# A two-layer streaming encoder on one core: the extra expert part fourth in order, and input norms taken by a product with a diagonal

## The chip, the core and the metric

The kernel runs on one core of a Trainium2 chip. TensorE (PE) multiplies out of SBUF into PSUM, which has eight banks of 512 float32 columns per partition; ScalarE (ACT) and VectorE (DVE) read PSUM and SBUF; GpSimd (POOL) works in SBUF; SyncE (SP), and here ACT and POOL too, issue DMA transfers from HBM. The engines run their own instruction streams and meet at semaphores. The metric is the time of one execution in device microseconds (us); lower is better.

## The reference, cut to what matters

```python
def reference(x, mix_norm, moe_norm, ev_w_in, ev_w_out, ...):      # x: 1 x 256 x 1024, float32
    for layer in range(2):
        h = rms_norm(x, mix_norm[layer])                 # x / sqrt(mean(x*x) + eps) * gain
        mix = even_layer_mixer(h, ...) if layer == 0 else odd_layer_mixer(h, ...)
        x = x + mix                                      # both mixers: h @ w_in, mixing, @ w_out
        h = rms_norm(x, moe_norm[layer])
        x = x + hierarchical_moe(h, ...)                 # 4 groups x 8 experts, 2 of one group per token
    return x
```

The input projections are 1024 x 2816 and 1024 x 3600; an expert has three 1024 x 128 matrices (gate, up, down).

## The kernel before, in words

The 256 tokens lie in X as two tiles of 128 tokens by 1024 features. A layer has four stages: input norm and projection, mixers, output projection, experts.

**Input norm.** `norm` squares each tile on ACT with a running sum (into MS), POOL makes the row factor 1/sqrt(mean + eps) (into RS), and DVE multiplies the tile by row factor and gain into H; the gain row lies in all partitions as GB, which layer 1 loads anew once the extra part's weights (SPW, in the same memory) are used (`gain`). PE then turns H by 16 transposes (`lhs`) into four PSUM banks, two 128-feature blocks to a bank. Each block pair is split into a rounded part HTH (ACT, `lhs_hi`) and the rest HTL (DVE, `lhs_lo`), so that products of rounded parts stand for float32 ones.

**Projection.** The weights come in chunks of up to 384 columns, each loaded by one DMA into one of four slots of RAW. A chunk is worked in four units of two feature blocks: ACT rounds a unit into WH (`split_hi`), DVE takes the rest into WL (`split_lo`), with six unit buffers, and PE forms three products per block and output (`project_unit`): 72 for a chunk of three outputs. `first_splits` does three units of a layer's first chunk ahead of the norm's blocks. ACT empties a chunk's banks when all its products are done (`evacuate`).

**Experts.** The 32 experts stand in eight parts q0 to q7 of four experts; a ninth, the extra part S (index QUADS), takes up to 128 tokens of the fullest expert beyond its 32 places. The list ORDER says in which order the parts are worked, GATHER_AFTER after which place PE gathers the tokens of the next group (group G = 4 is that of S). For each part PE does `gate_up` (hidden rows), `hidden_T`, `combine` of the part before (into X by DVE, `add_rows`) and `down`. Weights of even parts lie in RAW, of odd parts in XG and XD, of S in SPW. SP loads q0, q1, S, then q2 to q7 in order: gate and up matrices of part q once `gate_up` of q-2 is through (semaphore gu), down matrices once `down` of q-2 is (dn). SP's wait for its turn holds up every transfer behind it. After q7 come the first four chunks of layer 1, which wait for `down` of q6. XG, XD and WH, WL share memory, so layer 1's first split waits for the last `down` of layer 0.

Of the kernel before, what the change touches and what calls it, by code (L numbers as in the profile page):

```python
# [17 lines left out]
F32 = mybir.dt.float32  # L18
# [99 lines left out]
def program(nc, x, mix_norm, moe_norm, ev_w_in, ev_w_out, a_q_gain, a_k_gain, a_sinks, b_lb_logits,  # L118
# [4 lines left out]
    with ctx:  # L123
# [34 lines left out]
        GB = sb("GB", [P, D])  # L158
# [33 lines left out]
        TA = m.take("TA", [P, NT, 768])  # L192
        TB = m.take("TB", [P, NT, 1024])
# [122 lines left out]
        PROJ_BANKS = 6  # L316

# [51 lines left out]
        ORDER = list(range(6)) + [QUADS, 6, 7]  # L369
# [11 lines left out]
        GATHER_AFTER = {0: 1, 2: 2, 3: 3, 4: 4}  # L381
# [8 lines left out]
        def _(sp):  # L390
            xv = x.rearrange("b (i p) d -> p (b i) d", p=P)
            sp.dma_start(X[:, :, :], xv).then_inc(sem("x_in"), 16)
            sp.dma_start(CT[:, 0:P], consts[:, 0:P]).then_inc(sem("ct_in"), 16)
            sp.dma_start(GB[:, :], mix_norm[0].partition_broadcast(P)).then_inc(sem("g0_in"), 16)
# [18 lines left out]
            def chunks_in(l, what):  # L413

                w = (w_in if what == "in" else w_out)[l]
                for c, (_, c0, n) in enumerate(CHUNKS[l] if what == "in" else OUT_CHUNKS):
# [9 lines left out]
                    sp.dma_start(RAW[:, s, 0:KT * n].rearrange("p (k n) -> p k n", k=KT),  # L426
                                 w[0, :, c0:c0 + n].rearrange("(k p) n -> p k n", p=P)).then_inc(sem(f"landed{s}"), 16)
# [63 lines left out]
        def split_hi(act, i, j):  # L491
            u = unit_no[i, j]
            if u == min(unit_no[i, jj] for jj in range(4)):
                act.wait_ge(sem(f"landed{i % SLOTS}"), landed_value[i])
# [82 lines left out]

        NH, MS, MSE, RS, MSC = sm(64), sm(2), sm(2), sm(2), sm(6)
# [23 lines left out]
        def _(pool):  # L602
            link = linker(pool, "pool_step")
            link(nc.gpsimd.memset(NH, -0.5))
            n_par = 0
# [5 lines left out]
            def gain(n, src):  # L611
                pool.wait_ge(sem("dn"), downs(0, QUADS))
                pool.dma_start(GB[:, :], src.partition_broadcast(P)).then_inc(sem("gb_in"), 16)

            link(nc.gpsimd.memset(ROWS[:, :], 0.0))

            def norm(n):
                for i in range(NT):
                    pool.wait_ge(sem("ms"), n + i + 1)
                    rsqrt(pool, link, "rs", RS[:, i:i + 1], MS[:, i:i + 1], MSE[:, i:i + 1], 1.0)  # L620
# [4 lines left out]

            pool.dma_start(MKF[:, :, :], masks).then_inc(sem("mk_in"), 16)
            norm(0)
# [22 lines left out]
            for c in range(2):  # L650
                rows = slice(CH * c, CH * c + CH)
                link(nc.gpsimd.tensor_copy(MKC[rows, :, :], MKF[rows, 0:6, rows]), also="maskc")
# [48 lines left out]
            gain(2, mix_norm[1])  # L701
# [3 lines left out]
            pool.wait_ge(sem("h"), 4)  # L705
# [3 lines left out]
            for c in range(2):  # L709
                rows = slice(CH * c, CH * c + CH)  # L710
                link(nc.gpsimd.tensor_copy(YC[rows, :, :, :].rearrange("p i h t -> p (i h) t"),
                                           bc(ident[rows, rows], 1, [CH, 16, CH])), also="c_yi")
# [38 lines left out]
        def _(act):  # L751
            link = linker(act, "act_step")

            def norm(n):

                for i in range(NT):
                    if n == 0:
                        act.wait_ge(sem("x_in"), 16)
                    else:
                        residual_ready(act, n, i)  # L760
                    done(nc.scalar.activation(H[:, i, :], X[:, i, :], ACT.Square, scale=1.0 / 32,
                                              accum_out=MS[:, i:i + 1]), "ms")

            def lhs_hi(n, pieces=ALL_PIECES):

                for at, kb, bank in pieces:
                    act.wait_ge(sem("hT_ps"), 4 * n + at + 1)
# [3 lines left out]
            def evacuate(layer, c):  # L771
# [3 lines left out]
                for n in range(NT if kind == "tok" else w // P):  # L775
# [6 lines left out]
                    elif layer:  # L782
                        done(nc.scalar.activation(CB[:, 3 * c + n, 3:3 + T], ps[:, 0:T], ACT.Copy), "proj_ev")
# [8 lines left out]
            def first_splits(layer):  # L792
                for j in range(3):
                    split_hi(act, slot_of[layer, "in", 0], j)

            def in_projection(layer, between=lambda c: None, inside=lambda c, j: None):
                n = len(CHUNKS[layer])
                for c in range(n):
                    i = slot_of[layer, "in", c]
                    for j in range(3 if c else 0):  # L800
                        split_hi(act, i, j)
                        inside(c, j)
                    if c == 0:
                        lhs_hi(2 * layer)
                    else:
                        evacuate(layer, c - 1)
                    split_hi(act, i, 3)
# [29 lines left out]
            def moe(l):  # L837
# [6 lines left out]
                def gathered(g):  # L844
                    w = T if g < G else SPILL
                    for u in range(5):
                        t = 5 * ((G + 1) * l + g) + u
# [11 lines left out]
                def silu(t):  # L859
                    q = ORDER[t]  # L860
                    act.wait_ge(sem("gu"), gate_ups(l, q))
                    act.wait_ge(sem("m_gs"), (G + 1) * l + q // 2 + 1)
# [44 lines left out]
            def layer0_early(c):  # L907
                if c == 3:
                    act.wait_ge(sem("maskc"), 2)
                if c == 2:  # L910
                    act.wait_ge(sem("pt_ps"), 1)
# [4 lines left out]
                if c == 5:  # L916

                    act.wait_ge(sem("lb"), 1)
# [3 lines left out]

            norm(0)
            first_splits(0)
# [62 lines left out]
            first_splits(1)  # L987
# [6 lines left out]
            act.wait_ge(sem("c_pad"), 1)  # L994
# [101 lines left out]
        def _(dve):  # L1096
# [18 lines left out]
            def norm(n):  # L1115
                dve.wait_ge(*((sem("gb_in"), 16) if n else (sem("g0_in"), 16)))
                for i in range(NT):
                    dve.wait_ge(sem("rs"), n + i + 1)
                    done(stt(H[:, i, :], X[:, i, :], RS[:, i:i + 1], GB[:, :], MUL, MUL), "h")

            def lhs_lo(n, pieces=ALL_PIECES):
                for at, kb, bank in pieces:
                    dve.wait_ge(sem("hT_hi"), 4 * n + at + 1)
# [3 lines left out]
            def first_splits(layer):  # L1127
                for j in range(3):
                    split_lo(dve, slot_of[layer, "in", 0], j)

            def in_projection(layer, between=lambda c: None):
                for c in range(len(CHUNKS[layer])):
                    for j in range(3 if c else 0):
                        split_lo(dve, slot_of[layer, "in", c], j)
                    if c == 0:
                        lhs_lo(2 * layer)
                    split_lo(dve, slot_of[layer, "in", c], 3)
# [1120 lines left out]
```

## Time and profile before

| | us |
|---|---|
| median of 3 runs (620.03 to 623.84) | 622.05 |
| the profiled execution | 622.66 |
| its span, first to last instruction | 620.9 |
| PE busy / DVE / ACT / POOL in the span | 545.1 / 336.7 / 245.2 / 81.2 |
| the chain that ended last: PE, DVE, ACT, issue, DMA | 76%, 13%, 5%, 4%, 2% |
| mean granted TensorE clock (1 = 2.4 GHz) | 0.958 |

The profile is one execution; what lies outside the span is 1.8 us. A matmul record's length includes its way through the array, so pace is read from the distance between starts. In the chain, "issue" is time in which an engine waited for nothing that the trace shows; a DMA that lands is such a thing for PE. Traffic over the span is 233 GB/s on average, 406 to 413 GB/s in most slices of the two expert stages down to 1 or 2 GB/s in the mixers.

### The profile page before, as it was taken

Reading aid. Unit: us, or ns where it says so; the run is one execution under the profiler, and the core shown is the slowest. Engines: PE = TensorE matmul, PEld = TensorE weight load, DVE = VectorE, ACT = ScalarE, POOL = GpSimd, SP = SyncE. Lnnn points to the kernel's source line nnn. Section 1 sums busy time; section 2 is a strip of 40 time slices with the busy share of each in tenths; the row PEclk is TensorE's granted clock in tenths of the full one; section 3 lists DMA queues with packets and bytes.
Section 4 is the critical chain, followed back from the end, with each engine's and each line's share of the span. In section 5 each row is a group of like instructions: output and inputs, shape, how many; then the busy total and the mean of one; then the engine's idle time right before and its main releaser. Section 6 shows DMA issues by size and latency. Waiting matters only on the chain.

```text
span 620.9 us, 11990 instructions
## 1 busy us (share of the span) xinstructions
PE 545.1 (88%) x5109; PEld 451.7 (73%) x5109; DVE 336.7 (54%) x593; ACT 245.2 (39%) x457; POOL 81.2 (13%) x99
## 2 busy tenths in 40 slices
PE   2899986779979888884999999999999989788986
PEld 2899985679756466641999999899989856366642
DVE  2456759974562333447599655546646562433355
ACT  3453555254433133314545642443324533133221
POOL 6600242410100000001200290001110100000000
PEclk9999997969898999999899979999998898999999
DMA  8995400013989999999565252000021999999992
GB/s 310 276 344 167 170 2 1 1 68 125 398 341 413 410 406 409 409 410 374 170 204 186 66 194 69 2 3 4 2 69 66 407 335 392 409 409 409 409 409 112
DMA packets 55893, 145.24 MB, mean 234 GB/s; under 512 B 4260, under 2 KB 29040, under 8 KB 55712
## 3 DMA queue, kind: packets, MB, share of 16 engines
q1 hardware_dynamic: 54752, 142.47, 60.7%
q0 software_dynamic: 1088, 2.00, 1.5%
q8 instruction: 41, 0.67, 0.5%
q14 instruction: 12, 0.10, 0.0%
HBM read 143.40 MB, written 1.05 MB: 233 GB/s over the span
## 4 chain that ended last, share of the span: by engine, by line
PE 76%; DVE 13%; ACT 5%; issue 4%; DMA 2%; POOL 1%; SPq 0%; DVEq 0%; ACTq 0%
PE PS L1830 11%; PE PS L510 7%; PE PS L1791 7%; PE PS L511 7%; PE PS L512 6%; PE PS L1852 6%; PE PS L1866 3%; PE PS L546 3%; PE PS L547 3%; PE PS L548 3%; DVE WL L506 2%; PE PS L1867 2%; DVE X L1100 2%; PE PS L2126 2%; DMA RAW<-ev_w_in 2%
## 5 line engine op out<-in xcount | busy, mean ns | idle before, releaser
L506 DVE TENSOR_TENSOR WL<-RAW,WH 128x768 fp32r<-128x768 f32 (+2 forms) x96 | 82.8, 906 | 59.0 <-ACT WH L500 57.8
L510 PE MATMUL PS<-WH,HTH 128*128 128x384 f32 (+2 forms) x272 | 91.8, 338 | 3.1 <-DVE HTL L1100 1.4
L511 PE MATMUL PS<-WL,HTH 128*128 128x384 f32 (+2 forms) x272 | 90.3, 332 | 0.0
L512 PE MATMUL PS<-WH,HTL 128*128 128x384 f32 (+2 forms) x272 | 90.1, 331 | 0.0
L1100 DVE TENSOR_TENSOR X<-PS,X 128x512 f32<-128x512 f32 (+2 forms) x84 | 52.4, 662 | 62.6 <-PE PS L1867 49.0
L500 ACT ACTIVATE WH<-RAW 128x768 fp32r<-128x768 f32 (+2 forms) x96 | 70.7, 796 | 18.2 <-PE PS L512 10.4
L510 PEld LDWEIGHTS PS<-WH,HTH 128*128 128x128 f32 x272 | 53.1, 195 | 4.7 <-DVE HTL L1100 2.2
L511 PEld LDWEIGHTS PS<-WL,HTH 128*128 128x128 f32 x272 | 53.1, 195 | 0.0
L512 PEld LDWEIGHTS PS<-WH,HTL 128*128 128x128 f32 x272 | 52.8, 194 | 0.0
L546 PE MATMUL PS<-HTH,WH 128*128 128x256 f32 x160 | 46.6, 291 | 3.8 <-DVE HTL L1100 3.8
L547 PE MATMUL PS<-HTL,WH 128*128 128x256 f32 x160 | 46.1, 288 | 0.0
L548 PE MATMUL PS<-HTH,WL 128*128 128x256 f32 x160 | 46.0, 287 | 0.0
L878 ACT ACTIVATE YH<-PS 128x512 fp32r<-128x512 f32 x36 | 21.5, 597 | 60.7 <-PE PS L1852 60.7
L1100 DVE TENSOR_TENSOR YL<-PS,YH 128x512 fp32r<-128x512 f32 x36 | 24.9, 692 | 26.4 <-ACT YH L878 24.7
L1830 PE MATMUL PS<-XG,GT 128*32 128x256 f32 x512 | 30.6, 392 | 7.3 <-issue 7.3
L1866 PE MATMUL PS<-YH,PTR 128*128 128x512 f32 x64 | 29.1, 454 | 7.8 <-DVE X L1100 5.8
L1830 PEld LDWEIGHTS PS<-XG,GT 128*32 128x32 f32 x512 | 19.0, 114 | 23.3 <-issue 16.0
L1108 DVE SCALAR_TENSOR_TENSOR HID<-SIL,MW,PS 128x128 f32<-128x128 f32 x18 | 6.2, 347 | 54.6 <-ACT SIL L866 54.6
L546 PEld LDWEIGHTS PS<-HTH,WH 128*128 128x128 f32 x160 | 31.3, 196 | 4.7 <-DVE HTL L1100 4.6
L866 ACT ACTIVATE SIL<-PS,MW 128x128 f32<-128x128 f32 x18 | 6.6, 367 | 68.3 <-PE PS L1830 58.8
L1830 PE MATMUL PS<-RAW,GT 128*32 128x256 f32 x512 | 29.2, 380 | 3.2 <-issue 2.6
L547 PEld LDWEIGHTS PS<-HTL,WH 128*128 128x128 f32 x160 | 31.3, 196 | 0.0
(344 smaller groups left out, 1051.1 us busy)
## 6 DMA issues: line engine op xcount, KB each, us to landing
RAW<-moe_w_gate SPq DMA_DIRECT2D x32, 512.0 KB, 11.3
RAW<-moe_w_up SPq DMA_DIRECT2D x32, 512.0 KB, 12.3
RAW<-moe_w_down SPq DMA_DIRECT2D x32, 512.0 KB, 13.9
XG<-moe_w_gate SPq DMA_DIRECT2D x32, 512.0 KB, 14.3
XG<-moe_w_up SPq DMA_DIRECT2D x32, 512.0 KB, 14.7
XD<-moe_w_down SPq DMA_DIRECT2D x32, 512.0 KB, 14.7
RAW<-od_w_in SPq DMA_DIRECT2D x9, 1536.0 KB, 8.2
RAW<-ev_w_in SPq DMA_DIRECT2D x6, 1536.0 KB, 12.9
```

The costliest lines, as they stand in the source:

```text
L500: done(nc.scalar.activation(hi, raw, ACT.Copy), "unit_hi")
L506: done(nc.vector.tensor_tensor(out=lo, in0=raw, in1=hi.bitcast(F32), op=ALU.subtract), "unit_lo")
L510: nc.tensor.matmul(ps, ah, bh, start=start, stop=False)
L511: nc.tensor.matmul(ps, ah, bl, start=False, stop=False)
L512: return nc.tensor.matmul(ps, al, bh, start=False, stop=stop)
L546: nc.tensor.matmul(PS[:, bank, 0:T], wh[:, kk, cs], HTH[:, k, :], start=k == first, stop=False)
L547: nc.tensor.matmul(PS[:, bank, 0:T], wh[:, kk, cs], HTL[:, k, :], start=False, stop=False)
L548: last = nc.tensor.matmul(PS[:, bank, 0:T], wl[:, kk, cs], HTH[:, k, :], start=False, stop=k == final)
L1100: return nc.vector.tensor_tensor(out=out, in0=a, in1=b, op=op)
L1791: last = mm(bank[:, kk * T:kk * T + w], part[:, i, k * P:(k + 1) * P], pf[:, i, :], start=n == 0, stop=n == 3)
L1830: last = mm(PS[s, 0, T * (t % 2):T * (t % 2) + T], GT[:, g % 2, k, o + s.start:o + s.stop], w, start=k == 0, stop=k == KT - 1)
L1866: mm(bank, at_, YH[:, 512 * b:512 * b + 512], start=True, stop=False)
```

## The change

It does two things, with what they bring along.

The parts are worked in the order q0, q1, q2, S, q3 to q7 instead of q0 to q5, S, q6, q7, and the gathers follow (NTH numbers them).

Input norms: H is no longer formed. DVE writes the identity times the row factors (DGR, one 128 x 128 block per tile), PE multiplies X's blocks by it (`norm_T`), which turns and scales in one product, each 128-feature block into a bank of its own (NORM_BANK), and the gain, one value per partition once turned (GC), goes into the rounding (`norm_hi`, ACT) and the rest (`norm_lo`, DVE). GB and its two loads are gone. Layer 1 squares X in halves of 512 columns. X and the first weight chunk come in two transfers each, the identity and the gains by ACT's queue, the masks later; PE runs 14 products of the identity with itself ahead of layer 0's blocks and 10 ahead of layer 1's (`warm`); in a layer's first chunk norm blocks, splits and products alternate. Some semaphores are shared.

```diff
-        ORDER = list(range(6)) + [QUADS, 6, 7]
+        ORDER = [0, 1, 2, QUADS, 3, 4, 5, 6, 7]
-        GATHER_AFTER = {0: 1, 2: 2, 3: 3, 4: 4}
+        GATHER_AFTER = {0: 1, 1: G, 3: 2, 5: 3}
+        NTH = {g: n for n, g in enumerate([0] + list(GATHER_AFTER.values()))}
+        NORM_BANK = (0, 1, 2, 3, 6, 7, 1, 2)
...
         def _(sp):
-            sp.dma_start(X[:, :, :], xv).then_inc(sem("x_in"), 16)
-            sp.dma_start(CT[:, 0:P], consts[:, 0:P]).then_inc(sem("ct_in"), 16)
-            sp.dma_start(GB[:, :], mix_norm[0].partition_broadcast(P)).then_inc(sem("g0_in"), 16)
+            for i in range(NT):
+                sp.dma_start(X[:, i, :], xv[:, i, :]).then_inc(sem(f"x_in{i}"), 16)
...
+                    if i == 0:
+                        sp.dma_start(raw[:, 0:2], src[:, 0:2]).then_inc(sem("first"), 16)
+                        raw, src = raw[:, 2:], src[:, 2:]
...
         def _(pool):
-            def gain(n, src):
-                pool.wait_ge(sem("dn"), downs(0, QUADS))
-                pool.dma_start(GB[:, :], src.partition_broadcast(P)).then_inc(sem("gb_in"), 16)
...
+            norm(0)
             pool.dma_start(MKF[:, :, :], masks).then_inc(sem("mk_in"), 16)
-            norm(0)
...
         def _(act):
+                    for b in range(2):
+                        act.wait_ge(sem("comb_x"), 4 * PARTS - 3 + 2 * i + b)
+                        cs = slice(512 * b, 512 * b + 512)
+                        done(nc.scalar.activation(H[:, i, cs], X[:, i, cs], ACT.Square, scale=1.0 / 32,
+                                                  accum_out=MSQ[:, 2 * i + b:2 * i + b + 1]), "ms")
+            def norm_hi(layer, kb):
+                for k in (2 * kb, 2 * kb + 1):
+                    act.wait_ge(sem("hT_ps"), 12 * layer + k + 1)
+                    done(nc.scalar.activation(HTH[:, k, :], PS[:, NORM_BANK[k], 0:T], ACT.Copy,
+                                              scale=GC[:, KT * layer + k:KT * layer + k + 1]), "hT_hi")
...
         def _(dve):
             def norm(n):
...
-                    done(stt(H[:, i, :], X[:, i, :], RS[:, i:i + 1], GB[:, :], MUL, MUL), "h")
+                    done(ts(DGR[:, i, :], ident, RS[:, i:i + 1], MUL), "dg")
+            def norm_lo(layer, kb):
+                for k in (2 * kb, 2 * kb + 1):
+                    dve.wait_ge(sem("hT_hi"), 12 * layer + k + 1)
+                    ins = stt(HTL[:, k, :], PS[:, NORM_BANK[k], 0:T], GC[:, KT * layer + k:KT * layer + k + 1],
+                              HTH[:, k, :].bitcast(F32), MUL, SUB)
+                done(ins, "hT_lo")
...
-            first_splits(1)
             norm(2)
+            first_split(1)
...
         def _(pe):
+            def norm_T(layer, kb):
+                for kk in range(2):
+                    k = 2 * kb + kk
+                    for i in range(NT):
+                        if k == 0:
+                            pe.wait_ge(sem("dg"), 2 * layer + i + 1)
+                        last = mm(PS[:, NORM_BANK[k], i * P:(i + 1) * P], X[:, i, k * P:(k + 1) * P], DGR[:, i, :],
+                                  start=True, stop=True)
+                    done(last, "hT_ps")
             def in_projection(layer, between):
-                lhs(lambda i, k: H[:, i, k * P:(k + 1) * P], lambda i: pe.wait_ge(sem("h"), 2 * layer + i + 1))
-                for c in range(len(CHUNKS[layer])):
+                if layer:
+                    warm(10)
+                norm_T(layer, 0)
+                norm_T(layer, 1)
+                for j in range(4):
+                    pe.wait_ge(sem("hT_lo"), 8 * layer + j + 1)
+                    project_unit(pe, layer, "in", 0, j)
+                    if j < 2:
+                        norm_T(layer, j + 2)
+                between(0)
+                for c in range(1, len(CHUNKS[layer])):
```

Three places show what this does to the engines' streams. The names are the program's; "waits" are semaphores.

ScalarE from its first instruction. Before:

```order
L761 ACT_TABLE_LOAD
L761 ACTIVATE H,SM<-X 128x1024 [waits x_in] x2
L500 ACTIVATE WH<-RAW 128x768 [waits landed0]
L500 ACTIVATE WH<-RAW 128x768 x2
L768 ACTIVATE HTH<-PS 128x512 [waits hT_ps] x4
L500 ACTIVATE WH<-RAW 128x768
```

Now:

```order
L947 DMA CT<-consts 128x128
L948 DMA GR<-mix_norm 16x128
L768 ACT_TABLE_LOAD
L768 ACTIVATE H,SM<-X 128x1024 [waits x_in0]
L768 ACTIVATE H,SM<-X 128x1024 [waits x_in1]
L951 ACTIVATE SM<-PS 128x16 [waits pt_ps]
L509 ACTIVATE WH<-RAW 128x768 [waits first,pt]
L782 ACTIVATE HTH<-PS,SM 128x256 [waits hT_ps] x2
L509 ACTIVATE WH<-RAW 128x768 [waits landed0]
L782 ACTIVATE HTH<-PS,SM 128x256 [waits hT_ps] x2
```

One unit instead of three is split ahead of the norm's blocks, and only the second unit waits for the rest of the first chunk.

VectorE where layer 0's last sums end and layer 1 begins. Before:

```order
L1100 TENSOR_TENSOR X<-PS,X 128x512 x3
L1318 REGISTER_ALU
L1318 COMPARE_AND_BRANCH
L1308 UNCONDITIONAL_BRANCH [waits ov0_dve]
L506 TENSOR_TENSOR WL<-RAW,WH 128x768 [waits unit_hi] x3
L1108 SCALAR_TENSOR_TENSOR H<-X,SM,GB 128x1024 [waits rs,gb_in]
L1108 SCALAR_TENSOR_TENSOR H<-X,SM,GB 128x1024 [waits rs]
L1100 TENSOR_TENSOR HTL<-PS,HTH 128x512 [waits hT_hi] x4
```

Now:

```order
L1127 TENSOR_TENSOR X<-PS,X 128x512 x3
L1352 REGISTER_ALU
L1352 COMPARE_AND_BRANCH
L1342 UNCONDITIONAL_BRANCH [waits ov0_dve]
L1131 TENSOR_SCALAR DGR<-CT,SM 128x128 [waits rs] x2
L515 TENSOR_TENSOR WL<-RAW,WH 128x768 [waits unit_hi]
L1135 SCALAR_TENSOR_TENSOR HTL<-PS,SM,HTH 128x256 [waits hT_hi] x2
L515 TENSOR_TENSOR WL<-RAW,WH 128x768 [waits unit_hi]
```

The norm's own instructions come ahead of the splits, and only one split ahead of the first HTL.

TensorE where `gate_up` of S (SPW) follows the `down` of the part before it. Before, that part is q5 (XD):

```order
L1852 MATMUL PS<-XD,HIDT 32x512 [waits y_lo]
L1852 MATMUL PS<-XD,HIDT 32x512 x3
L1830 MATMUL PS<-SPW,GT 128x256 [waits hid,spill_in,g_ev]
L1830 MATMUL PS<-SPW,GT 128x256 x7
L1840 MATMUL PS<-CT,HID 128x128 [waits hid_c,m_gs,hid]
```

Now it is q2 (RAW):

```order
L1911 MATMUL PS<-RAW,HIDT 32x512 [waits y_lo]
L1911 MATMUL PS<-RAW,HIDT 32x512 x3
L1889 MATMUL PS<-SPW,GT 128x256 [waits hid,spill_in,g_ev]
L1889 MATMUL PS<-SPW,GT 128x256 x7
L1899 MATMUL PS<-CT,HID 128x128 [waits hid_c,m_gs,hid]
```

S has moved ahead of three parts whose weights SP still has to load.

## Rows read from the trace of the kernel before

**Rows 1.** Timeline of the program's start: start, length, engine, instruction, idle before it.

```profile
2.20 2.51 SPq L426 DMA_DIRECT2D RAW<-ev_w_in  x2
...
5.65 1.06 ACT L761 ACTIVATE H<-X 128x1024 f32<-128x1024 f32 x1 [3.63 <-DMA X<-x]
...
8.20 0.56 POOL L589 TENSOR_TENSOR SM<-SM 128x1 f32<-128x1 f32 x1
...
13.16 2.31 ACT L500 ACTIVATE WH<-RAW 128x768 fp32r<-128x768 f32 x3 [5.32 <-DMA RAW<-ev_w_in]
...
17.39 0.58 PE L546 MATMUL PS<-HTH,WH 128*128 128x256 f32 x1 [3.63 <-DVE HTL L1100]
...
28.46 0.39 ACT L787 ACTIVATE TQ<-PS 128x256 f32<-128x256 f32 x1 [5.99 <-PE PS L548]
```

**Rows 2.** Timeline from layer 0's last parts to layer 1's first chunk.

```profile
266.48 0.65 POOL L613 DMA_DIRECT2D GB<-mix_norm  x1 [101.20 <-PE PS L1852]
...
276.12 3.66 PE L1830 MATMUL PS<-XG,GT 128*32 128x256 f32 x64 [0.57 <-issue]
...
287.04 3.05 DVE L1100 TENSOR_TENSOR X<-PS,X 128x512 f32<-128x512 f32 x4
290.90 2.70 DVE L506 TENSOR_TENSOR WL<-RAW,WH 128x768 fp32r<-128x768 f32 x3 [0.81 <-issue]
...
292.00 1.16 POOL L589 TENSOR_TENSOR SM<-SM 128x1 f32<-128x1 f32 x1
...
294.85 3.67 PE L1715 MATMUL PS<-CT,H 128*128 128x128 f32 x16 [5.49 <-DVE H L1108]
298.72 0.46 PE L546 MATMUL PS<-HTH,WH 128*128 128x256 f32 x1 [0.19 <-DVE HTL L1100]
...
307.63 0.94 ACT L783 ACTIVATE CB<-PS 128x256 f32<-128x256 f32 x3 [5.30 <-PE PS L548]
```

**Rows 3.** Windows: busy by engine (instructions), then granted clock, DMA share, GB/s.

```profile
20.00:22.00 2.00, 2.00 (x11) 2.00 (x11) 1.73 (x2) 0.37 (x1) 2.00 (x3) 1.00 1.26 122
22.00:24.00 2.00, 2.00 (x18) 2.00 (x17) 0.96 (x1) 0.47 (x1) 1.87 (x3) 1.00 0.78 200
...
292.00:293.00 1.00, 0.00 (x0) 0.00 (x0) 1.00 (x2) 0.00 (x0) 1.00 (x1) 0.53 1.05 369
...
299.00:300.00 1.00, 1.00 (x10) 1.00 (x10) 1.00 (x3) 1.00 (x2) 0.90 (x1) 1.00 0.77 184
...
542.60:544.00 1.40, 1.32 (x25) 1.00 (x29) 0.00 (x0) 0.00 (x0) 0.00 (x0) 1.00 1.05 418
```

**Rows 4.** The chain that ended last: start, length, what.

```profile
111.11 2.00 PE PS L1954 x16
...
227.65 1.29 issue
...
539.61 3.07 issue
...
556.73 1.30 issue
...
577.58 3.64 PE PS L1791 x32
...
586.08 3.67 PE PS L1830 x16
...
595.27 3.71 PE PS L1830 x64
...
604.63 3.58 PE PS L1830 x64
```

**Rows 5.** Groups by line and form: count, busy us, mean ns, idle before.

```profile
L851 ACT ACTIVATE GT<-PS,GP 128x256 f32<-128x256 f32 x32 | 15.2, 474 | 17.5 <-PE PS L1791 15.7
...
L1108 DVE SCALAR_TENSOR_TENSOR SL<-CB,PT,SL 128x256 f32<-128x256 f32 x36 | 15.3, 482 | 0.4
```

**Rows 6.** The page's DMA issues: count, KB each, median us to landing.

```profile
XG<-moe_w_gate SPq DMA_DIRECT2D x32, 512.0 KB, 14.3
```

More of the change, by code:

```diff
@@ L157, in program @@
         gb = top[0]
-        GB = sb("GB", [P, D])
+        top[0] += D * 4
+        DGR = at("DGR", [P, NT, P], gb)
         arena = top[0]
@@ L192, in program @@
         TA = m.take("TA", [P, NT, 768])
+        GR = at("GR", [P, P], m.at)
         TB = m.take("TB", [P, NT, 1024])
@@ L492, in split_hi @@
             u = unit_no[i, j]
-            if u == min(unit_no[i, jj] for jj in range(4)):
+            if u == 0:
+                act.wait_ge(sem("first"), 16)
+            elif u == 1 or i and u == min(unit_no[i, jj] for jj in range(4)):
                 act.wait_ge(sem(f"landed{i % SLOTS}"), landed_value[i])
@@ L618, in norm @@
                 for i in range(NT):
-                    pool.wait_ge(sem("ms"), n + i + 1)
-                    rsqrt(pool, link, "rs", RS[:, i:i + 1], MS[:, i:i + 1], MSE[:, i:i + 1], 1.0)
+                    pool.wait_ge(sem("ms"), 2 + 2 * (i + 1) if n else i + 1)
+                    link(nc.gpsimd.tensor_scalar(out=MSE[:, i:i + 1], in0=MSQ[:, 2 * i:2 * i + 1], scalar1=MSQ[:, 2 * i + 1:2 * i + 2],
+                                                 scalar2=EPS, op0=ALU.add, op1=ALU.add))
+                    done(nc.gpsimd.tensor_tensor(out=RS[:, i:i + 1], in0=MSE[:, i:i + 1], in1=NH[:, 0:1], op=ALU.pow), "rs")
             def moe_scale(l):
@@ L651, in _ @@
                 rows = slice(CH * c, CH * c + CH)
-                link(nc.gpsimd.tensor_copy(MKC[rows, :, :], MKF[rows, 0:6, rows]), also="maskc")
+                link(nc.gpsimd.tensor_copy(MKC[rows, :, :], MKF[rows, 0:6, rows]), also="mask")
             link(nc.gpsimd.memset(RST[:, :], 1.0))
@@ L700, in _ @@
                 return
-            gain(2, mix_norm[1])
             norm(2)
             residual_ready(pool, 2)
-            pool.wait_ge(sem("h"), 4)
+            pool.wait_ge(sem("hT_ps"), 13)
             done(nc.gpsimd.memset(CB[:, :, 0:3], 0.0), "c_pad")
@@ L790, in evacuate, with first_split @@
                             done(nc.scalar.activation(TF[:, blk - 4, :], ps[:, 0:T], ACT.Tanh, scale=0.5), "proj_ev")
-            def first_splits(layer):
-                for j in range(3):
-                    split_hi(act, slot_of[layer, "in", 0], j)
+            def first_split(layer):
+                split_hi(act, slot_of[layer, "in", 0], 0)
             def in_projection(layer, between=lambda c: None, inside=lambda c, j: None):
@@ L799, in in_projection @@
                     i = slot_of[layer, "in", c]
-                    for j in range(3 if c else 0):
-                        split_hi(act, i, j)
-                        inside(c, j)
                     if c == 0:
-                        lhs_hi(2 * layer)
-                    else:
+                        for j in range(4):
+                            norm_hi(layer, j)
+                            if j < 3:
+                                split_hi(act, i, j + 1)
+                    else:
+                        for j in range(3):
+                            split_hi(act, i, j)
+                            inside(c, j)
                         evacuate(layer, c - 1)
-                    split_hi(act, i, 3)
+                        split_hi(act, i, 3)
                     between(c)
@@ L921, in layer0_early @@
                                                   bias=LBO[:, h:h + 1]), "b_ln")
+            act.dma_start(CT[:, 0:P], consts[:, 0:P]).then_inc(sem("gain_in"), 16)
+            act.dma_start(GR[0:2 * KT, :], mix_norm.rearrange("l (k p) -> (l k) p", p=P)).then_inc(sem("gain_in"), 16)
             norm(0)
-            first_splits(0)
+            act.wait_ge(sem("pt_ps"), 1)
+            act.wait_ge(sem("pt"), done(nc.scalar.activation(GC, PS[:, 7, 0:2 * KT], ACT.Copy), "pt"))
+            first_split(0)
             in_projection(0, layer0_early)
@@ L1907, in overflow @@
                 pe.end_ifs()
-            pe.wait_ge(sem("ct_in"), 16)
+            pe.wait_ge(sem("gain_in"), 32)
+            done(nc.tensor.transpose(PS[:, 7, 0:2 * KT], GR[0:2 * KT, :], ident[0:2 * KT, 0:2 * KT]), "pt_ps")
+            warm(14)
             in_projection(0, parameters)
```

75 lines of the change are left out of this document (41 added, 34 removed).

## The prediction

> **What bounds the kernel now.** The page's shares name PE, but the two halves of the change meet stages with different limits, so I read the stages one by one: the timeline of the start, the timeline between the layers, the windows for pace and clock, then the chain of waits for the expert stages.
>
> At the start the projection's first products begin at 17.39. Two things hold them. The first weights land at 13.16, behind X, the identity and the broadcast gain, and three splits of ACT run before its first block of the norm. After that PE runs without a gap: the first bank is copied at 28.46, 11.07 after the first product [rows 1]. In layer 1 the same chunk of 72 products takes from 298.72 to 307.63, 8.91 [rows 2]. The difference of 2.16 is pace: in 20 to 22 us PE starts 11 products in 2 us, in the next 2 us 18; the clock column says 1.00 for both, so at the start the pace of products tells the clock, not that column [rows 3]. All that this stage feeds comes later by as much, up to the expert loads, since SP sends those when the projections' buffers come free.
>
> Between the layers the last sum into X ends at 290.09 (287.04 and 3.05), and the products begin 8.63 later. DVE spends 290.90 to 293.60 on three splits and only then forms H; POOL's last row factor takes 1.16 beside those splits where it took 0.56 at the start; PE stands 5.49 and then does 16 transposes in 3.67 [rows 1, 2]. In 292 to 293 the granted clock is 0.53, half rate; by 299 it is back at full [rows 3].
>
> The expert stages are bound by the weights' transfers: while PE waits ahead of q3 in layer 1, DMA runs at 418 GB/s [rows 3]. PE waits 3.07 ahead of q3 and twice 1.30 (one is shown) ahead of q4 and q5; in layer 0 three times 1.1 to 1.3 (one is shown). S comes behind these waits; then q6 and q7 start without a wait in layer 1 [rows 4], and q7 with one of 0.57 in layer 0 [rows 2].
>
> **The change part by part, the start.** X's second half lands no later than X did, 5.65. The first half is squared while the second travels, so of two squares in series (1.06 each) one falls out, and the last row factor comes at 7.7 instead of 8.76 (8.20 and 0.56) [rows 1]. The two diagonal blocks are shorter than the nearest row, 0.48 for twice the columns [rows 5]: 0.25, so 7.95. PE has 14 products of warming ahead of its blocks. A plain float32 product stands as two instructions: line 1954 has 8 products in a step and 16 rows, in 2.00, so 0.25 each at full rate, 0.5 at half [rows 4]. After 294.85 PE ran 4.15 before it was at full rate (by 299.0); at that, 8.3 products go at half and 5.7 at full: 5.6. They start when identity and gains land, now the first transfers of ACT's queue: not before 2.2, when the weights' first issue began, not after X's 5.65 [rows 1]; I take 4.0. So warming ends at 9.6, after the diagonal is ready, and sets the time. Then 0.5 for the first block, and ACT, DVE, DVE in series at 0.47, 0.48, 0.48 [rows 5] for the first pair: 11.5. Unit 0 is split by then, for its weights are the first quarter of the chunk, with nothing but X ahead. The chunk takes 8.9 at full rate and 8 products more, for blocks 4 to 7, at 0.25: 2.0. Its first bank is free at 22.4 instead of 28.46: **6.1 less**.
>
> The ends: identity not before X (1.65 later) and half rate until after unit 0 (2.16) leave 2.2; warming done by 7.95 gives 7.7. If the rest of the chunk still landed at 13.16, its split and its pair of blocks would start unit 1 at 15.8 instead of 14.7, 1.1 less; but 0.5 MB of gains no longer lie ahead of it, and the 0.45 MB of masks are issued after the row factors. POOL's 17 parameter transfers, queued behind both, keep their time: masks moved behind the factors, factors 1 us earlier. What hides ACT's two issues is its wait for X; DVE's eight smaller rests (0.48 each) and four splits of 0.90 make 1.86 per unit beside 2.2 of PE, so they stay covered, with little left.
>
> **Between the layers.** After 290.09: half a square with its sum, 0.8; POOL's two steps, which no split of DVE slows now, 0.85; the diagonal and the way between engines, 0.45: 292.2. PE's last product ends with the sum before it (about 289.4), the test for overflow takes 0.81 as on DVE [rows 2], and 10 products at 0.25 end at 292.7, so warming ends the wait here too, by 0.5. Block and pair (0.5 and 1.43): products from 294.6 instead of 298.72. The chunk again takes 10.9 instead of 8.9, which gives 2.0 back: its bank is free at 305.5 instead of 307.63, **2.1 less**. What was hidden and is not now are splits 1 to 3; they run beside unit 0 and the blocks. Ends: 4.1 if the later blocks cost nothing; nothing gained if the clock falls in spite of warming (4.15 at half, 2.1).
>
> **S fourth, layer 0.** PE's work is the same, transfers too. S (9.19, from 586.08 to 595.27) and its gather (3.64 at 577.58) [rows 4] now stand where PE used to wait, and its three waits and the 0.57 gather in one place: PE would be at q7 at 271.8 instead of 276.12. But q7's weights set that start. GB's 0.5 MB, issued at 266.48 [rows 2], went through the same engines; at 418 GB/s that is 1.25. Without it q7 starts at 274.9: **1.25 less**, and nothing from the order itself. Ends 0 and 1.25.
>
> **S fourth, layer 1.** Here is no GB. q3 starts at 542.68 and q4 at 558.03, 15.35 apart; three more such steps put q7's weights at 604.1, against a start at 604.63 [rows 4]: 0.5 at most. PE would be there at 599.0 (less 5.67 of waits) and stand 5.1. A wait of 3.07 left the clock at 1.00; one of 5.49 saw it fall after some 3 us [rows 2, 3]. 5.1 is nearer to the second, so I take the fall: 4.15 at half lose 2.1. **1.6 more** (ends 0.5 less and 2.1 more).
>
> The Trainium skill, page "TensorE: Matmul & The Clock Gate", section "Why this matters for your kernels", asks to avoid long idle gaps between bursts of matmuls, as the array goes back to half rate. By that rule the change is ill placed, since it joins short waits into long ones, and both expert stages would pay 2.1: 616.3. The trace agrees at 5.49 and not at 3.07.
>
> **The sum** against the profiled execution: 622.66 less 6.1, 2.1 and 1.25, plus 1.6: 614.8. The median of the runs is 0.6 lower, so 614.2.
>
> **Rivals.** *The clock stays up in layer 1's wait*: without the 2.1, 612.1. For it speaks the dense work ahead of that wait, which the wait of 3.07 had too; against it the length.
>
> *Both waits drop the clock*: layer 0's wait before q7 is 3.1, as long as the one that did not. 616.3.
>
> *The start gives little*: the identity lands with X and the clock is at half until unit 0 is through: 2.2 instead of 6.1, 618.1. For it: 16 transposes at the start did not bring the pace of 22 us, and X, weights and identity share the engines. Against it: PE is now busy without a break of over half a us from the identity on.
>
> *Expert loads run dry*: SP sends q5's gate and up matrices when q3's `gate_up` is through, and that is now 12.8 later less the wait q3 had (3.07, or about 1.1): 9.8 to 11.7. Those transfers stood 14.3 from issue to landing [rows 6], so at worst 2.6 of queue is left, and everything of SP behind that wait is late too. If a transfer needs 4 on an empty queue, 1.4 are lost per stage: 617.0.
>
> *Slower*: the clock falls ahead of q7 in both stages and does not come back in their tail, which is 13.97 long in layer 0 (276.12 to 290.09) and sparse after `gate_up`. If PE's part of it, some 10, doubles, both stages lose 10: 622.05 less 9.45 plus 20 is 632.6. It outweighs the gains from 4.7 per stage on. Against it: the 64 products of q7's `gate_up` take 7.2 at half rate, longer than the 4.15 that the return took.
>
> *More than forecast*: warming ends by 7.95, later blocks hide, no fall: 609.5 or so.
>
> **How the numbers follow.** Forecast 0.40 (614.2, give or take 1.2), clock stays 0.22, both fall 0.10, little at the start 0.12, dry loads 0.07, slower 0.04, more 0.05. The range goes from the last to just past the little start, 609.5 to 618.5; outside lie the slower case, and parts of the two at its ends. One per cent, about what a measurement of this kernel can tell from no change, is 6.2, so faster means under 615.8: most of the forecast (0.36), the two better cases (0.27), and a part of the others (0.07): 0.70. Slower over 628.3: 0.04. Between: 0.26.
>
> **What would show it.** Start: products of the first unit at about 11.5 and the first bank copied at about 22.4; if PE stands between warming and blocks, warming is not what sets it. Pace: 18 products in 2 us from the first unit on. Between the layers: POOL's last factor near 0.6 instead of 1.16, products 4.6 after the last sum instead of 8.6. Experts: no waits ahead of q3 to q5, one of about 3 and one of about 5 ahead of q7; in the window behind the longer one a clock of 0.5; DMA at over 400 GB/s throughout. The prediction is wrong if q7's weights land at another time than PE's waits let me think, or if a stage that I hold for hidden, DVE's rests above all, sets the pace of a first chunk.

## The result, and the profile after

| | before | changed |
|---|---|---|
| median of 22 runs each, us | 622.92 (620.03 to 625.07) | 619.77 (615.17 to 622.74) |
| ratio to before | | 0.9951, 95% interval 0.9934 to 0.9967 |
| the profiled execution and its span | 622.66, 620.9 | 615.17, 613.4 |

The change gains 3.1, not the 7.9 of the forecast, and 619.8 lies outside the range. Ratios, here and below, are taken from executions of the faster state alone, so that a median beside one can include slower ones; a gain in us is that of the ratio. The profiled execution is the fastest of the 22, so its gain of 7.5 has to be taken apart stage by stage before it is believed.

The timeline of the start, against [rows 1] (start, length, engine, instruction, idle before):

```profile
5.30 5.98 PE L1774 MATMUL PS<-CT 128*128 128x128 f32 x28
8.15 0.29 DVE L1131 TENSOR_SCALAR DGR<-CT,SM 128x128 f32<-128x128 f32 x1 [0.86 <-POOL SM L629]
11.12 1.95 PE L1768 MATMUL PS<-DGR,X 128*128 128x128 f32 x16
13.27 0.39 PE L555 MATMUL PS<-HTH,WH 128*128 128x256 f32 x1 [0.19 <-DVE HTL L1135]
...
23.88 0.39 ACT L809 ACTIVATE TQ<-PS 128x256 f32<-128x256 f32 x1 [1.59 <-PE PS L557]
```

The diagonal is complete at 8.44, but PE is still warming until 11.12. Products begin 4.1 earlier than before and the first bank is copied 4.6 earlier (28.46 to 23.88).

The timeline from layer 0's last part to layer 1's first chunk, against [rows 2]:

```profile
270.88 4.97 PE L1889 MATMUL PS<-XG,GT 128*32 128x256 f32 x64 [4.34 <-issue]
...
283.14 3.05 DVE L1127 TENSOR_TENSOR X<-PS,X 128x512 f32<-128x512 f32 x4
...
285.94 2.50 PE L1774 MATMUL PS<-CT 128*128 128x128 f32 x20 [0.48 <-issue]
287.47 0.58 POOL L629 TENSOR_TENSOR SM<-SM 128x1 f32<-128x1 f32 x1
288.27 1.98 PE L1768 MATMUL PS<-DGR,X 128*128 128x128 f32 x16
290.44 0.39 PE L555 MATMUL PS<-HTH,WH 128*128 128x256 f32 x1 [0.19 <-DVE HTL L1135]
...
301.06 0.94 ACT L805 ACTIVATE CB<-PS 128x256 f32<-128x256 f32 x3 [1.58 <-PE PS L557]
```

Two things are to be seen. From the last sum into X (283.14 and 3.05) to layer 1's products it takes 4.25 where it took 8.63, and POOL's factor is at 0.58 again. But q7's products, 3.66 before, take 4.97 behind a wait of 4.34. Layer 1 shows the same, and no wait ahead of q3 to q5 is left in either layer:

```profile
593.76 5.35 PE L1889 MATMUL PS<-XG,GT 128*32 128x256 f32 x64 [3.72 <-issue]
```

The windows name the reason (busy by engine, then granted clock, DMA share, GB/s); the first lies in layer 0's wait and the products of q7 behind it, the second in the warming of layer 1, the last two in layer 1's wait and in the products behind it:

```profile
270.20:273.60 3.40, 2.72 (x28) 1.55 (x32) 0.00 (x0) 0.00 (x0) 0.00 (x0) 0.50 1.02 408
286.00:288.00 2.00, 2.00 (x18) 2.00 (x19) 0.47 (x2) 0.88 (x4) 1.29 (x3) 1.00 1.06 373
590.00:594.40 4.40, 0.68 (x16) 0.50 (x16) 1.38 (x2) 0.60 (x1) 0.00 (x0) 1.00 1.03 410
594.50:597.80 3.30, 3.30 (x37) 2.00 (x33) 0.00 (x0) 0.00 (x0) 0.00 (x0) 0.50 0.78 308
```

In layer 0 the clock has fallen to its lower level, 1.2 GHz, in the last 0.7 of the joined wait. In layer 1 it is still up when the wait ends at 593.76 and falls 0.7 later, under q7's products. The weights arrive at 408 to 410 GB/s meanwhile. Between the layers the clock stays up.

The difference of the two profiled executions, cut at events that both have (negative: the changed kernel is faster):

| stretch | before | changed | difference |
|---|---|---|---|
| to the first bank copied | 28.46 | 23.88 | -4.58 |
| to q0's first products, layer 0 | 150.67 | 150.52 | -0.15 |
| to q7's first products | 96.99 | 96.48 | -0.51 |
| to the end of the last sum into X | 13.97 | 15.31 | +1.34 |
| to layer 1's first bank | 17.54 | 14.87 | -2.67 |
| to q0's first products, layer 1 | 198.60 | 196.84 | -1.76 |
| to q7's first products | 98.22 | 95.86 | -2.36 |
| to the start of PE's last product | 12.84 | 14.54 | +1.70 |
| to the end of the span | 3.6 | 5.1 | +1.5 |

Their sum is -7.5. Two lines among them, -1.76 and -2.36, are put down to scatter: over the profiles below, layer 1's projection and mixers take 196.8 to 201.7 with no relation to the change (207 in one), and 98.22 stands alone, since the twelve others have 95.5 to 96.3, with the old order too. None of the twelve has the old norms and the old order together, so for the second line this is likely and not shown. Without these two, -3.4 is left, close to the median's -3.1; with the second counted it would be -5.7, outside the interval of the ratio (2.1 to 4.1).

### The profile page after: what moved, and what is told of

Same layout as the page of the kernel before. It is cut to its first block, busy times and chain, and to the rows that moved or that the text cites. A ratio compares the mean times of both kernels' runs of the same rounds, so it can differ in the third digit from the quotient of the medians.

```text
span 613.4 us, 12187 instructions
## 1 busy us (share of the span) xinstructions
PE 551.3 (90%) x5190; PEld 455.7 (74%) x5190; DVE 337.4 (55%) x601; ACT 249.3 (41%) x470; POOL 80.8 (13%) x99
## 4 chain that ended last, share of the span: by engine, by line
PE 78%; DVE 12%; ACT 5%; issue 3%; POOL 1%; DMA 1%; ACTq 0%; DVEq 0%
PE PS L1889 11%; PE PS L519 7%; PE PS L1850 7%; PE PS L520 7%; PE PS L521 7%; PE PS L1911 6%; PE PS L1925 3%; PE PS L555 3%; PE PS L556 3%; PE PS L557 3%; PE PS L1926 2%; DVE X L1127 2%; PE PS L2188 2%; DVE WL L515 2%; PE PS L2209 2%
## 5 line engine op out<-in xcount | busy, mean ns | idle before, releaser
L515 DVE TENSOR_TENSOR WL<-RAW,WH 128x768 fp32r<-128x768 f32 (+2 forms) x96 | 85.1, 924 | 44.3 <-ACT WH L509 44.0
L1889 PE MATMUL PS<-XG,GT 128*32 128x256 f32 x512 | 33.6, 420 | 8.1 <-issue 8.1
L557 PEld LDWEIGHTS PS<-HTH,WL 128*128 128x128 f32 x160 | 30.1, 188 | 0.0
```

The source lines that it names most:

```text
L515: done(nc.vector.tensor_tensor(out=lo, in0=raw, in1=hi.bitcast(F32), op=ALU.subtract), "unit_lo")
L557: last = nc.tensor.matmul(PS[:, bank, 0:T], wl[:, kk, cs], HTH[:, k, :], start=False, stop=k == final)
L1889: last = mm(PS[s, 0, T * (t % 2):T * (t % 2) + T], GT[:, g % 2, k, o + s.start:o + s.stop], w, start=k == 0, stop=k == KT - 1)
```

## The experiments

All times are ratios to the kernel before on the same chip. Two theories stood at the outset: that the loss is in the expert stages, by the fall of the clock (mine after the first look), and that the start or the boundary gives less in most runs than in the one profiled.

**The changed kernel again.**

> The changed kernel, unaltered, for a second profile and more times. Its 22 times stood from 615.2 to 622.7 with a median of 619.8, and the one that was profiled first, 615.2, was the fastest of them. Theory A (the clock's falls differ from run to run: mean granted clocks between 0.948 and 0.962): the median is again 619 to 620.5, and a profile of a run near 620 shows more stretches at half rate than that of 615.2, in the expert stages behind the wait ahead of q7 or in the mixers, with all start times of transfers alike. Theory B (the first profile is typical and the median was a matter of the chip): median 615 to 616.

Measured: 618.28 (613.43 to 622.38), 0.9935 (0.9902 to 0.9968). Its profiled run, 618.0, has 23.56 for the first bank, the same boundary (14.87), and q7's products run in part at half rate again, as the clock falls 1.0 behind the end of either wait:

```profile
271.85 5.35 PE L1889 MATMUL PS<-XG,GT 128*32 128x256 f32 x64 [3.32 <-issue]
596.10 5.35 PE L1889 MATMUL PS<-XG,GT 128*32 128x256 f32 x64 [3.41 <-issue]
```

The median lies between the two theories (619 to 620.5, and 615 to 616) and decides for neither. The two profiles show that the first was lucky in the stretch from the first bank to q0's products (150.5 against 152.8 in layer 0, 196.8 against 198.2 in layer 1), and typical in its start and its experts.

**The order alone**, in the kernel before (the gathers' indices renumbered as in the change).

```diff
-        ORDER = list(range(6)) + [QUADS, 6, 7]
-        GATHER_AFTER = {0: 1, 2: 2, 3: 3, 4: 4}
+        ORDER = [0, 1, 2, QUADS, 3, 4, 5, 6, 7]
+        GATHER_AFTER = {0: 1, 1: G, 3: 2, 5: 3}
```

> The kernel before with the new order of the parts and its gathers alone (norms as they were). By the stage sums of the first profile of the changed kernel the order costs 1.3 and 1.9 behind q7's late start and gives 0.5 and 2.5 ahead of it: about nothing, 0.997 to 1.003 of before. If the loss of some 4.5 that separates the median from the sum lies in the expert stages, this kernel is slower than before by 3 to 5: 1.005 to 1.008. The forecast's own terms (1.25 less, 1.6 more, the first not here since the gain row is still loaded) give 1.6 more: 1.003.

Measured: 627.17, 1.0079 (1.005 to 1.0107), 4.9 slower.

```profile
277.53 6.17 PE L1831 MATMUL PS<-XG,GT 128*32 128x256 f32 x64 [5.65 <-issue]
605.83 5.87 PE L1831 MATMUL PS<-XG,GT 128*32 128x256 f32 x64 [5.17 <-issue]
```

The waits are longer here, and so is the time at half rate. In layer 0 the gain row is still loaded; in layer 1 PE comes to q7 sooner (90.45 behind q0's products, against 92.14 in the changed kernel). The tails behind q7's start are 16.51 and 15.09 (to the last sum, to the last product) against 13.97 and 12.84: 2.5 and 2.3, together 4.8, which is the whole loss.

**The norms alone**: the changed kernel with the old order and gathers.

> The changed kernel with the old order of the parts and the old gathers: the norms by the diagonal alone. The start gave 4.6 and the layer boundary 2.7 in the first profile: 7.3 less than before, 0.988, if the loss lies in the order. If the start or the boundary gives less in most runs than in the one profiled, 2 to 4 less than before: 0.994 to 0.997, no faster than the whole change.

Measured: 615.69, 0.9883 (0.9839 to 0.9927), 7.3 faster. q7 follows without a wait and at full rate:

```profile
270.40 3.64 PE L1889 MATMUL PS<-XG,GT 128*32 128x256 f32 x64
596.24 3.64 PE L1889 MATMUL PS<-XG,GT 128*32 128x256 f32 x64
```

The halves add up: 7.3 less and 4.9 more make 2.4 less, where the whole shows 3.1 (2.1 to 4.1). The norms earn it all, and the order gives about half of it back: 4.9 when it is changed alone, 4.2 and 3.2 by the lead of the norms alone over the two measurements of the whole.

**The wait filled.** That it is the clock, and not the order otherwise, is tried by keeping PE busy in the wait.

```diff
+                    if t == PARTS - 2:
+                        pe.wait_ge(sem("g_ev"), 5 * (G + 1) * (l + 1))
+                        warm(14)
                     if t + 1 < PARTS:
                         gate_up(t + 1)
```

> The changed kernel with 14 products of the identity with itself (3.5 us at full rate, their results unused) on TensorE ahead of q7's gate and up products in both layers, where it waits 4.3 and 3.7 for the weights. If the clock's fall in that wait is what costs there (4.97 and 5.35 for products that take 3.66 at full rate), this kernel is faster than the changed one by 1.3 and 1.7 at least, 3 together, more if the typical run loses more there than the first one profiled: 616 to 617 or less. If these falls cost nothing, because something else ends later, it is the same within 1, or slower if the fillers end behind the weights.

Measured: 616.07, 0.9881 (0.9838 to 0.9925), as fast as the norms alone.

```profile
272.25 3.66 PE L1889 MATMUL PS<-XG,GT 128*32 128x256 f32 x64 [1.87 <-issue]
599.04 3.66 PE L1889 MATMUL PS<-XG,GT 128*32 128x256 f32 x64 [0.81 <-issue]
```

The weights come no earlier, what is left of the waits is 1.87 and 0.81, and q7's products are at 3.66 again, the tails at 13.97 and 12.86. The order costs by the clock.

**Less warming at the start**: 6 products instead of 14, then none, both with the norms alone.

```diff
-            warm(14)
+            warm(6)
```

> The norms alone (the order of before), with 6 instead of 14 products of warming ahead of layer 0's blocks. The profiles show the second diagonal block written at 8.4 to 8.6 and the 14 warming products through at 11.1 to 11.5. If warming sets the start, as the forecast has it, 6 products end at about 8.4, the blocks follow at half rate (2.0 a pair) and the first products of the projection come at about 11.9 instead of 12.6 to 13.3, the first bank at 22 to 22.5: 1 to 1.5 less than with 14. If the products then run at half rate for longer, the first bank comes at 24 or later and nothing is won. Also: 32 fewer instructions of TensorE might leave its last code fetch, at 611 in the runs with 5.1 to 5.6 from the last sum's product to the end, beyond the end, so that this stretch is 3.6 as before.

> The norms alone with no warming at all ahead of layer 0's blocks. The diagonal is ready at 8.5 either way. If products ahead of the blocks bring the clock up, as the forecast has it, blocks and first unit now run at half rate for some 4 to 5 more: the first bank at 23.5 to 24.5 against 22.2 with 6 products, no better than with 14. If the clock comes up by itself at some 10 to 11, or the blocks are enough, the first bank comes at 22.2 again or earlier.

Measured: with 6, 613.02, 0.983 (0.9796 to 0.9864); with none, 615.66, 0.9901 (0.9866 to 0.9936), on another chip. Both intervals overlap that of 14 (0.9883), but not each other (0.9864 against 0.9866). The timelines of the start say something else. With 6:

```profile
5.66 2.93 PE L1774 MATMUL PS<-CT 128*128 128x128 f32 x12
...
8.38 3.21 PE L1768 MATMUL PS<-DGR,X 128*128 128x128 f32 x16
...
11.56 0.39 PE L555 MATMUL PS<-HTH,WH 128*128 128x256 f32 x1
...
22.18 0.38 ACT L809 ACTIVATE TQ<-PS 128x256 f32<-128x256 f32 x1 [1.59 <-PE PS L557]
```

With none:

```profile
8.51 2.98 PE L1768 MATMUL PS<-DGR,X 128*128 128x128 f32 x14 [0.36 <-DVE DGR L1131]
...
11.25 0.38 PE L555 MATMUL PS<-HTH,WH 128*128 128x256 f32 x1
...
21.85 0.38 ACT L809 ACTIVATE TQ<-PS 128x256 f32<-128x256 f32 x1 [1.59 <-PE PS L557]
```

The 14 products cost 1.6 to 2.0 (first bank at 23.8 in the mean of seven profiles), and at the start warming buys nothing: without it the blocks run slower (2.98 for 14 of their instructions, against 1.95 for 16) but start earlier, and from 11.25 on the chunk takes its 10.6 as it does behind 14. Of the two courses given for none, the one that follows from the forecast (23.5 to 24.5) missed, and the other came. Why the times with none are longer than those with 6 stays open: the start in its one profile, which is the fastest of its six executions, is 0.3 shorter.

**No warming between the layers**, with the norms alone.

```diff
-                if layer:
-                    warm(10)
```

> The norms alone, without the 10 products of warming ahead of layer 1's blocks. They run from 0.4 after the end of the last product to the diagonal, 2.5 long. If they hold the clock up, as the forecast has it, TensorE now stands about 2.7 ahead of the blocks and the clock falls behind it: the first chunk's bank comes up to 2.1 later than the 14.9 after the last sum that four profiles show. If a gap of 2.7 is too short for a fall (2.51 and 3.07 were, in two profiles), nothing changes: 14.9 again and the time of the norms alone, 0.988 of before.

Measured: 0.9865 (0.9829 to 0.9901). In its profile PE has a gap of 1.90 ahead of the first block, and the clock is down behind it, though a wait of 3.07 had left it up [rows 3, 4]:

```profile
286.98 0.72 PE L1768 MATMUL PS<-DGR,X 128*128 128x128 f32 x2 [1.90 <-DVE DGR L1131]
288.04 2.99 PE L1768 MATMUL PS<-DGR,X 128*128 128x128 f32 x14 [0.35 <-DVE DGR L1131]
```

```profile
287.20:290.40 3.20, 2.85 (x13) 2.56 (x13) 1.80 (x4) 1.14 (x3) 1.54 (x4) 0.50 1.06 373
```

The first bank comes 15.70 after the last sum instead of 14.87. Here warming is worth 0.8, which the times can't resolve.

**A transfer in layer 0's experts.**

```diff
+            pool.wait_ge(sem("dn"), downs(0, QUADS))
+            for j in range(3):
+                pool.dma_start(SPW[:, j * D:(j + 1) * D], moe_w_down[0, 0, j]).then_inc(sem("dummy"), 16)
             norm(2)
```

> The changed kernel with three transfers of 0.5 MB, whose data nobody reads, issued by GpSimd where the kernel before loaded the gain row, behind the extra part's last use of its weights. The forecast took 1.25 off layer 0's experts for the one transfer that the change removes. If a transfer there delays q7's weights by its bytes at 418 GB/s, the start of q7's products moves 3.8 away from the issue of q2's weights: 96 to 97.5 instead of 91.7 to 93.5. If the queues have room in that stretch, the distance stays at 91.7 to 93.5, and the forecast's 1.25 was never there.

Measured: 625.14, 1.0026 (0.9994 to 1.0057). In the SP queue q2's weights are issued at 176.49, and q7 starts 97.18 later:

```profile
273.67 6.09 PE L1894 MATMUL PS<-XG,GT 128*32 128x256 f32 x64 [5.92 <-issue]
```

In the changed kernel it was 92.68 and 91.66, in the one with fillers 93.53. 4.6 for 1.5 MB, against 3.8 by the rate: transfers there are paid in full or more. They were issued at 218.87, the gain row of the kernel before at 266.48, so this is the price of a load in that stage and not of that row.

**The end of the program.** From PE's last product to the end of the span it takes 3.6 before, with the order alone and with the fillers, and 5.1 to 5.6 in the eight other profiles of the changed norms in which the code had not been moved as it is below. The queues of the changed kernel in its last stretch (packets, MB, share of 16 engines; then the issue, KB, us to landing):

```profile
q1 hardware_dynamic: 239, 0.42, 32.4%
q8 instruction: 1, 0.02, 1.6%
q14 instruction: 1, 0.01, 1.0%
...
out<-X SPq DMA_DIRECT2D x1, 256.0 KB, 3.5
```

The rows are those of 609.78 to 613.4. A code fetch of 16 KB, which the profile counts on the same 16 engines, falls among the output's packets. It does so in all eight profiles with the longer end and in none of the five with the shorter one; by what way it holds the output up is not shown. With 6 warming products, 32 instructions fewer, it was still there (5.41). First it was tried with more instructions ahead:

```diff
-                for _ in range(4):
+                for _ in range(2 if l else 4):
                     mm(PS[:, 0, :], ident, CT[:, C_DEC:C_DEC + 512], start=True, stop=True)
+                for _ in range(14 if l else 0):
+                    mm(PS[:, 0, 0:32], ident, ident[:, 0:32], start=True, stop=True)
```

> The norms alone, with layer 1's four products that fill TensorE's wait for the routing made two long and 14 short ones: as long a fill, 24 more pairs of instructions ahead of the last part. In three profiles of the changed norms the last output rows land 5.1 to 5.6 after the last product starts, in the three others 3.6; in the former a code fetch of 16 KB on another queue runs at 610.6 to 613.0, between the output's packets. If that fetch costs the 1.5 to 2, moving it ahead of the output by these instructions gives 3.6: 1.5 to 2 less than the norms alone. If the longer end has another cause, it stays at 5.1 to 5.6.

Measured: 619.76, 0.9924 (0.989 to 0.9959). The fetch still falls among the output's packets and the end takes 5.41, so this one decided nothing. Its profile comes from one of its longer executions, and no size is taken from it. It does show where that execution lost time: the granted clock is 0.50 from 487 to 506, a stretch in which the short products stand, and from layer 1's first bank to q0's products it takes 207.0 where the others take 196.8 to 201.7. Then only the place of the code was moved, by instructions that never run:

```diff
                     with pe.Fori(0, G * E) as e:
                         pe.wait_ge(sem(f"ov{l}_dve"), 3 * e + 4)
+                        if l == 0:
+                            warm(36)
```

> The norms alone with 6 warming products, and 36 products written into the body of layer 0's loop for overflowing experts, which is jumped over and never runs: nothing is executed that was not, but all later code of TensorE lies 9 KB further on, as far behind the changed kernel's as in the run with the fillers ahead of q7, the one changed kernel of seven whose end took 3.6. In the others a code fetch of 16 KB falls 2.3 behind the last product's start, among the output's packets, and the end takes 5.1 to 5.6. If that fetch is the cause, the end is 3.6 here and the median 1.5 to 2 under that with 6 warming products: 611 to 611.5. If the end is longer for another reason (queues, when the output is sent), it stays above 5.

Measured: 612.88, 0.9844 (0.9809 to 0.988). In the last stretch the fetch is gone from between the output's packets, and the end takes 3.6 (rows of 610 to 612.7):

```profile
q1 hardware_dynamic: 362, 0.64, 64.1%
q14 instruction: 1, 0.01, 1.3%
out<-X SPq DMA_DIRECT2D x1, 256.0 KB, 2.0
```

So the end depends on where the code lies, which the profile shows. The expected 611 to 611.5 was missed: the median didn't move against that with 6 warming products and the code unmoved (613.02, on another chip). The 1.8 is less than the intervals of these runs can tell, some 2.2 to either side.

**The whole change with the clock held**: fillers ahead of q7, and 6 warming products.

> The whole change, new order included, with 14 filling products ahead of q7 and 6 warming products at the start. If the new order costs by the clock alone, this kernel equals the norms alone with 6 warming products: 0.983 of before, 612.5 to 613.5, with tails of 13.97 and 12.85 behind q7. If the order had a gain of its own, hidden so far by the clock's fall, it is faster than that by 1 to 2.5 and q7 starts earlier behind q0's first products than 96 to 97.7. If the order costs otherwise too, it is slower than 614.

Measured: 612.06, 0.9848 (0.9811 to 0.9885).

```profile
268.65 3.66 PE L1889 MATMUL PS<-XG,GT 128*32 128x256 f32 x64 [0.62 <-issue]
591.67 3.66 PE L1889 MATMUL PS<-XG,GT 128*32 128x256 f32 x64 [1.70 <-issue]
```

Its end takes 3.6 as well, so its fair partner is the kernel with moved code: the same chip, the same 6 products, the same end, the old order. That has 612.88, 0.9844, and the two are equal: once the clock is held, the order costs nothing, and what it gains is too little for the times to show. From q0's products to q7's it takes 96.3 in layer 0, the mean of four profiles of the new order, against 97.2 in six of the old one, and 95.8 against 95.8 in layer 1. This kernel, the norms alone with 6 and the one with moved code beat both kernels by their intervals.

## Why the prediction was wrong, step by step

**The start, 6.1 less: right in kind, 1.3 too much.** Over the seven profiles with 14 warming products the first bank comes at 23.2 to 24.6, 23.8 in the mean, against 28.5 and 28.9 with the old norms: 4.85. The sum had warming start at 4.0, between its bounds; the identity and gains were there at 5.1 to 5.5. That warming sets the time was right, but the reason to grant it was not: without any, the products come 2.0 earlier (11.25 against 13.27) and the chunk takes the same 10.6. The rival of a small gain, 2.2, is out.

**Between the layers, 2.1 less: 2.7.** The steps came as told (POOL's factor 0.58, products 4.25 after the last sum against 4.6 forecast). The later blocks cost 1.7 (10.62 for the chunk against 8.91), not 2.0.

**S fourth, layer 0, 1.25 less and nothing from the order: this is the step whose mechanism failed.** A transfer there is paid, as the three loads show, but of the 1.25 only 0.7 appears (96.99 before, 96.3 in the mean of four, which lie from 95.5 to 97.3). Even that is not shown to come from the missing row: the six profiles with the old order and the changed norms, which don't load it either, have 97.2 in the mean. With the new order alone, which does load it, it is 97.78. The larger miss is the clock: I put PE's wait at 3.1 and held it for harmless, since [rows 4] had one of 3.07 at full clock [rows 3]. The same rows spoke against that: in the wait of 5.49 from 289.36 on, the 0.53 of 292 to 293 puts the fall at 292.07, only 2.7 in. The wait was 4.34 and 3.32, and the clock fell in the first and 1.0 behind the end of the second. In the first profile PE came to q7 0.5 earlier and the weights 0.7 later than the sum had them, counted from q0's products. Behind the fall, the tail grew by 1.3 and 1.7, and by 2.5 with the order alone.

**S fourth, layer 1, 1.6 more: the mechanism held**, with 1.7 in the tail in both profiles. The wait was 3.7 and 3.4, not 5.1, and the clock fell only behind it. The gain of 0.5 ahead of it was none: the old order reaches q7 as early (95.8 in the mean of either order).

**What was not in the sum**: 1.5 to 2.0 at the end, from a code fetch among the output's packets, which the code of the new norms brought there.

Put together with the measured sizes: 4.85, 2.7 and 0.7 less, 1.5 and 1.7 more in the tails, 1.7 more at the end, is 3.4 less, inside both measured intervals (2.1 to 4.1, and 2.0 to 6.1). No single term would have carried the time out of the range. The end (1.7, put at nothing), layer 0's clock (1.5, put at nothing) and the start (1.3 too much) are of like size, layer 0's load adds 0.5, and the boundary makes up for 0.6. The rival *expert loads run dry* is out, as q7's weights are no later behind q0's products in the new order; so is *slower*, as the tails grew by 1.3 to 1.7 and not by 10. The rival *both waits drop the clock* was the true course of the experts; it had 0.10 and 616.3, and lacked what the start fell short by and the end. The Trainium skill, page "TensorE: Matmul & The Clock Gate", section "Why this matters for your kernels", asks to keep gaps between bursts of matmuls short; the forecast set this against the wait of 3.07, and the traces side with the page in all eight waits of 3.3 and more that stand ahead of q7. Behind the shorter gap of 1.90 ahead of layer 1's blocks the clock fell too, so here the length alone is not the measure.

What stays open: why runs of one kernel differ by up to 9 us. Their mean clocks differ too (0.948 or 0.949 in the seven longest of the changed kernel's 22, 0.954 to 0.962 in the seven shortest). The two profiles of the changed kernel show one place: in 160 to 175, ahead of layer 0's experts, the granted clock is 0.89 in the first and 0.66 in the second. Whether that is where the others differ is not shown.

## What to carry to other kernels

In this kernel, where transfers set the time of a stage, moving compute into its stalls earned nothing: the waits only joined, and the joined wait cost more than its parts, because the clock fell in it or just behind it. Such a wait can be filled with products whose results nobody reads, up to just short of the landing, which here returned what the reordering had lost. A profile that is the fastest of its kind has to be read by stretches, and the stretches that other profiles of the same code don't repeat taken out, before its gain is credited to a change.

## What the runs showed that was not expected

- Code that is never run moved the end of the program: 3.6 instead of 5.1 to 5.6 from the last product to the end, by 36 products in a loop body that is jumped over.
- Warming at the start was worth nothing in the profiles (first bank at 21.85 without, 22.18 with 6 products, 23.8 with 14), and between the layers 0.8.
- A wait's length alone did not tell whether the clock falls: 3.07 and, with the norms alone, 2.51 ahead of q3 left it up, a gap of 1.90 ahead of layer 1's blocks did not.
